# Encoder trunk: the pooled branch kept features-first, from its product to the output projection

### What is the reference?

```python
def pool_mixer(u, pool_w, pool_scale):          # u: (B, L, 256)
    ...                                         # mean over a window, minus u, for 4 groups of 64
        outs.append(jnp.einsum('blc,cd->bld', mixed, pool_w[gi]))
    return jnp.concatenate(outs, axis=-1) * pool_scale

# in the layer, x: (B, L, 1024)
y_pool = pool_mixer(u, pool_w[l], pool_scale[l])                           # 256 features
y_mlstm = mlstm_mixer(q, k, v, o, gates, gate_b[l], mh_norm_g[l])          # 768 features
x = x + jnp.matmul(jnp.concatenate([y_pool, y_mlstm], axis=-1), w_out[l])  # (1024, 1024)
x = x + expert_choice_ffn(rmsnorm(x, norm2_g[l]), w_router[l], w_gate[l], w_up[l], w_down[l])
```

### What was edited?

The pooled branch's products swap their operands: the pooling weights are stationary and the features-first activations stream through, so that each bank receives features by tokens. The result goes to a DRAM tensor of its own, 256 features by 1408 tokens. The projection loads its two blocks of a tile straight as stationary operands and transposes only the other six. The load of these blocks waits for the last product of the tile that used the buffer before. ScalarE's copy of the first four blocks takes only the two that remain. The counts of five `warm` calls and one `keep_busy` call change as well, three of the `warm` calls go altogether.

```diff
-    y_d = nc.dram_tensor("mixer_out", (T, Y_W), F32, kind="Internal").ap()
+    y_d = nc.dram_tensor("mixer_out", (T, PAIR), F32, kind="Internal").ap()
+    pool_d = nc.dram_tensor("pool_features", (2 * P, T), F32, kind="Internal").ap()
...
         def load_y(sp, n):
             i = ORDER_B[n]
             if n >= 2:
                 multiplied(sp, ("yT", n - 2, 1))
-            sp.dma_start(y_t[n % 2], y_d[i * P:(i + 1) * P, :]).then_inc(y_in[n % 2], 16)
+            sp.dma_start(y_t[n % 2][:, D_POOL:Y_W], y_d[i * P:(i + 1) * P, :]).then_inc(y_in[n % 2], 16)
+
+        def load_pool(sp, n):
+
+            if n >= 2:
+                multiplied(sp, ("wo", n - 2, 1))
+            pooled = y_t[n % 2][:, 0:D_POOL].rearrange("p (j t) -> p j t", j=2)
+            sp.dma_start(pooled, pool_d.rearrange("(j p) t -> p j t", p=P)[:, :, tile_cols(ORDER_B[n])]).then_inc(y_in[n % 2], 16)
...
-                            sp.dma_start(y_d[:, j * P:(j + 1) * P].rearrange("(i p) n -> p i n", p=P),
-                                         ypool[j].rearrange("p (i n) -> p i n", n=P)).then_inc(ypool_out, 16)
+                            sp.dma_start(pool_d[j * P:(j + 1) * P, :], ypool[j]).then_inc(ypool_out, 16)
...
                 for n in range(2):
                     load_y(sp, n)
+                    load_pool(sp, n)
                     load_x3(sp, n)
...
                     if n + 2 < NT:
                         load_y(sp, n + 2)
                         load_x3(sp, n + 2)
+                        load_pool(sp, n + 2)
...
-                warm(13, 5)
+                warm(11, 5)
                 token_factors(0)
-                warm(14, 5)
+                warm(11, 5)
...
                 gate_rows(NT - 2)
-                warm(3, 5)
                 gate_rows(NT - 1)
...
                 def gate_columns():
-                    warm(6, 5)
                     pe.wait_ge(rows_ready, 1)
...
                                 for g in range(3):
                                     b = bank(("po", j, g))
-                                    for a in range(4 * g, min(4 * g + 4, NT)):
-                                        c = (a - 4 * g) * P
-                                        last = pe.matmul(ps[b][:, c:c + P], src[:, tile_cols(a)], pw[:, j, :], start=True, stop=True)
-                                    last.then_inc(full[b], 1)
+                                    lo, hi = 512 * g, min(512 * g + 512, T)
+                                    pe.matmul(ps[b][:, 0:hi - lo], pw[:, j, :], src[:, lo:hi], start=True, stop=True).then_inc(full[b], 1)
                     tokens_by_block(p, 0, 4 + 4 * p)
-                    if p == 0:
-                        warm(4, 5)
...
-                        for k in range(4):
+                        for k in range(D_POOL // P if name == "yT" and h == 0 else 0, 4):
                             last = pe.transpose(ps[b][:, k * P:(k + 1) * P], source(4 * h + k), ident[:, :])
...
                 def transpose_y(n):
-                    pe.wait_ge(y_in[n % 2], 16 * (n // 2 + 1))
+                    pe.wait_ge(y_in[n % 2], 32 * (n // 2 + 1))
...
+                def mixer(n, k):
+
+                    return (y_t if k * P < D_POOL else yT_t)[n % 2][:, k * P:(k + 1) * P]
...
                     for k in range(KT):
-                        last = pe.matmul(ps[b][:, :], yT_t[n % 2][:, k * P:(k + 1) * P], wout[:, k, 512 * h:512 * h + 512],
+                        last = pe.matmul(ps[b][:, :], mixer(n, k), wout[:, k, 512 * h:512 * h + 512],
                                          start=k == 0, stop=k == KT - 1)
...
                 soft_affinities(2)
-                keep_busy(38, ("ix", 0))
+                keep_busy(35, ("ix", 0))
```

More of the change, by code:

```diff
@@ L560, in _ @@
                         sp.wait_ge(y_scaled, 1)
-                        sp.dma_start(y_d[:, D_POOL:D_POOL + PAIR].rearrange("(i p) n -> p i n", p=P),
+                        sp.dma_start(y_d.rearrange("(i p) n -> p i n", p=P),
                                      area("og", NT * PAIR).rearrange("p (i n) -> p i n", i=NT)).then_inc(y_out, 16)
@@ L1102, in _, with move @@
                         last_norm(p)
-                def move(key, out, parts=P, w=512):
+                def move(key, out, parts=P, w=512, at=0):
                     multiplied(act, key)
-                    act.activation(out, ps[plan[key][0]][0:parts, 0:w], ACT.Copy).then_inc(free[plan[key][0]], 1)
+                    act.activation(out, ps[plan[key][0]][0:parts, at:w], ACT.Copy).then_inc(free[plan[key][0]], 1)
                 def halves(name, n, slots):
                     for h in range(2):
-                        move((name, n, h), slots[n % 2][:, 512 * h:512 * h + 512])
+                        lo = D_POOL if name == "yT" and h == 0 else 512 * h
+                        move((name, n, h), slots[n % 2][:, lo:512 * h + 512], at=lo - 512 * h)
                 def exponentials(part):
@@ L2013, in project @@
                             for g in range(QUARTERS):
-                                last = pe.matmul(ps[b][g * TAIL:(g + 1) * TAIL, 0:w], yT_t[n % 2][:, k * P:k * P + TAIL],
+                                last = pe.matmul(ps[b][g * TAIL:(g + 1) * TAIL, 0:w], mixer(n, k)[:, 0:TAIL],
                                                  wout[:, k, 512 * h + g * w:512 * h + (g + 1) * w], start=k == 0, stop=k == KT - 1)
```

### What does the profiler show before the change?

One profiled execution on the slowest core, in us unless ns is written; L12 is line 12 of the kernel. 1 busy time (PEld: TensorE's weight loads), 2 busy tenths in 40 slices (PEclk: granted clock), 3 DMA queues, 4 the chain that ended last, 5 costly groups with the idle time before them and its releaser, 6 DMA issues.

```text
span 1766.1 us, 25121 instructions
## 1 busy us (share of the span) xinstructions
PE 1735.0 (98%) x10359; PEld 1403.2 (79%) x10359; DVE 420.5 (24%) x987; ACT 383.8 (22%) x890; POOL 298.4 (17%) x330
## 2 busy tenths in 40 slices
PE   9999999999999999999999999999999999999996
PEld 5556556855555774555899999999999999999996
DVE  4562113621020560069201101011010110101105
ACT  3335224332131533455000000000000000000005
POOL 0080022520101253443000010100101001010010
PEclk9999999999999999999999999999999999999998
DMA  9211012321110535534577676876859758587585
GB/s 297 78 51 52 20 36 76 90 89 36 36 39 18 163 101 182 177 99 154 197 251 278 214 250 232 294 250 211 279 205 310 261 187 283 212 307 255 181 278 227
DMA packets 178721, 307.28 MB, mean 174 GB/s; under 512 B 11068, under 2 KB 63468, under 8 KB 178528
## 3 DMA queue, kind: packets, MB, share of 16 engines
q1 hardware_dynamic: 171408, 283.30, 46.5%
q0 software_dynamic: 7248, 23.09, 5.2%
HBM read 275.02 MB, written 31.35 MB: 173 GB/s over the span
## 4 chain that ended last, share of the span: by engine, by line
PE 95%; ACT 1%; DVE 1%; DMA 1%; issue 1%; SPq 0%; POOL 0%; DVEq 0%; ACTq 0%; POOLq 0%
PE bank L2118 32%; PE bank L2138 16%; PE bank L1890 12%; PE bank L1867 9%; PE bank L2019 8%; PE bank L1801 3%; PE bank L1837 2%; PE bank L1953 2%; PE bank L1934 1%; PE bank L1849 1%; PE bank L1846 1%; PE bank L1845 1%; PE bank L2162 1%; PE bank L2093 1%; PE bank L1972 1%; PE bank L1943 1%
## 5 line engine op out<-in xcount | busy, mean ns | idle before, releaser
L2118 PE MATMUL bank<-arena 128*128 128x164 f32 x4096 | 579.7, 303 | 0.3 <-DVE arena L1658 0.3
L2118 PEld LDWEIGHTS bank<-arena 128*128 128x128 f32 x4096 | 571.8, 190 | 0.5 <-DVE arena L1658 0.5
L2138 PE MATMUL bank<-arena 128*128 128x164 f32 x2048 | 296.4, 303 | 0.4 <-DVE arena L1669 0.4
L2138 PEld LDWEIGHTS bank<-arena 128*128 128x128 f32 x2048 | 286.7, 190 | 0.6 <-DVE arena L1669 0.6
L1890 PE MATMUL bank<-arena 128*128 128x512 f32 (+1 forms) x576 | 214.0, 534 | 0.0
L1890 PEld LDWEIGHTS bank<-arena 128*128 128x128 f32 x576 | 110.0, 191 | 102.5 <-issue 92.7
L1669 DVE TENSOR_TENSOR arena<-bank,arena 128x328 f32<-128x328 f32 x64 | 32.0, 500 | 655.8 <-ACT arena L1241 655.8
L821 POOL DMA_INDIRECT residual<-arena,cur_scatter x30 | 44.9, 1497 | 691.3 <-DVE arena L1678 633.8
L1867 PE MATMUL bank<-arena 128*128 128x384 f32 x480 | 155.7, 485 | 0.0
L1241 ACT ACTIVATE arena<-bank 128x328 f32<-128x328 f32 x64 | 28.4, 443 | 558.5 <-PE bank L2118 558.5
L2019 PE MATMUL bank<-arena 128*128 128x512 f32 x320 | 146.0, 599 | 0.8 <-issue 0.8
(11 more groups left out here) (273 smaller groups left out, 1504.2 us busy)
## 6 DMA issues: line engine op xcount, KB each, us to landing
arena<-in_w_up SPq DMA_DIRECT2D x32, 2048.0 KB, 14.7
arena<-in_w_down SPq DMA_DIRECT2D x32, 2048.0 KB, 10.3
arena<-in_w_gate SPq DMA_DIRECT2D x32, 2048.0 KB, 8.3
arena<-in_w_in SPq DMA_DIRECT2D x7, 1536.0 KB, 6.5
arena<-in_x_sample SPq DMA_DIRECT2D x14, 512.0 KB, 5.9
arena<-x_features_first SPq DMA_DIRECT2D x11, 512.0 KB, 7.8
arena<-decay_rows SPq DMA_DIRECT2D x22, 256.0 KB, 4.6
arena<-state_rows SPq DMA_DIRECT2D x44, 128.0 KB, 4.0
```

The costliest lines, as they stand in the source:

```text
L2118: last = pe.matmul(ps[2 * w + fp % 2][:, a * SLOTS:(a + 1) * SLOTS], ring[2 * (fp // 2) + w][:, k, f * P:(f + 1) * P], xeT[:, k, SIDE[side ...
L2138: last = pe.matmul(to, ring[4 + dp // 2][:, k, dt * P:(dt + 1) * P], hidT[:, k, :], start=k == 0, stop=k == KT - 1)
```

### How long did it take before?

| what | value |
|---|---|
| median of 3 runs | 1764.13 us |
| lowest, highest | 1763.55, 1764.77 us |
| the profiled execution, its time | 1767.92 us |
| the profiled execution, its span | 1766.1 us |
| TensorE busy | 1735.0 us, 98% |
| VectorE, ScalarE, GpSimd busy | 24%, 22%, 17% |
| output projection, its products (L2019) | 146.0 us |
| all transpositions for it and the router (L1972) | 22.9 us |
| mean granted TensorE clock | 0.995 of full speed |

### Faster or slower?

Change in run time: +0.55%.

| | before | changed |
|---|---|---|
| median of 7 runs | 1764.77 us | 1775.9 us |
| lowest, highest | 1763.55, 1767.82 us | 1771.08, 1779.33 us |
| ratio, 95% interval | | 1.0055, 1.0042 to 1.0068 |
| the profiled execution, its time and span | 1767.92, 1766.1 us | 1774.73, 1772.9 us |
| mean granted clock of the profiled execution | 0.995 | 0.992 |

The changed kernel is slower by 0.55%, some 10 us (11.1 us between the medians). Its runs also scatter over 8 us, and the longer ones have the lower mean clock: 0.993 in the run of 1771.08 us, 0.992 at 1773.95, 0.991 at 1775.9 and 0.990 at 1779.33. In the 13 runs of the kernel before that stood beside the first experiments it is 0.994 to 0.997.

The account below looks back on a forecast made before the run. TensorE was taken to bound the kernel where the change acts, busy for 98% of the span. 1764.1 less 5.4 of gains plus 5.5 of waits made about 1764.2 us; predicted 1764.0, range 1759.5 to 1768.0.

Parts of the forecast that it names:

- The wait at the short tile: Short tile's projection: pooled load issued about 790.9 lands about 795, a 5 us stall, some 0.5 taken back from ScalarE's wait.
- the last tile: Projection of the last tile, whose loads leave late as well: about 1 us more.
- the wait is paid in full: Late pooled loads in the output projection: TensorE sets the last addition, so 5.5 us are paid in full.
- 2.2 us of gain for the identity products taken out: Ahead of gate columns and keys, work behind them starts at once: 2.2 of 2.66 us gained; others give nothing.
- The six ahead of the gate columns: Identity products ahead of the gate columns, 1.50 us, with work behind them that starts at once.
- The four ahead of the keys: Identity products ahead of the keys, 1.16 us, with work behind them that starts at once.
- The transpositions: Output projection: two of 16 dropped in each of 11 tiles, 22 at 0.13 us each, 2.9 us gained.
- The pooled products: Pooled branch: 22 pairs of passes taking 5.1 us become six wide ones at 4.8, 0.3 us less.

Follow-up runs that it names:

- the first experiments: Four kernels run together: changed kernel with early pooled loads 1765.07 us, identity products restored 1783.53, short tile's wait filled 1781.94, early loads plus identity products 1775.57.

### Why was the prediction wrong?

The prediction was 1764.0 us, no change, in a range of 1759.5 to 1768.0. Measured were 1775.9 us against 1764.77. The main cause of the loss is the late load of the pooled blocks at the short tile: TensorE stood idle for 5.06 us and then ran 6 us at half clock. With these blocks loaded early into buffers of their own, and nothing else undone, the kernel took 1765.07 us, against 1765.46 for the kernel before beside it.

- **The wait at the short tile was foreseen and rightly sized:** 5.5 us net. The prediction said that the pooled load goes out behind the residual's rows and lands about 5 us after the short first half is over, and costs about 1 us at the last tile. The trace has 5.06 and 0.75 us, and a wait of 0.4 us for ScalarE behind them is gone, 5.4 net. It also held that the wait is paid in full although VectorE ranks beside it: the start of the ranked indices moved from 845.41 to 850.59 us, though the projection had started 0.9 us earlier.
- **The step that failed first: the wait was charged as idle time alone,** and the lower clock behind it at nothing. Behind it the granted clock was 0.50 for 6 us; 14 transpositions took 3.25 us for 1.75, and 64 narrow products 3.30 for 1.96, 2.84 us more. With 20 unread identity products in the gap and the load just as late, both ran at full speed. So a wait of 5.1 us cost 7.9. With the identity products of the kernel before put back and the load still late it was nearly the same: a wait of 5.38 us, then 3.25 us for the 14 transpositions and 2.62 for the 64 products. The profile of the kernel before had a small case of this. Behind idle times of 1.17 and 0.49 us the clock (the third number from the end) is 0.83:

```profile
570.00:580.00 10.00, 8.33 (x93) 5.21 (x93) 1.16 (x3) 4.79 (x15) 0.00 (x0) 0.83 0.55 206
```

- **The second: 2.2 us of gain for the identity products taken out.** They were read as work with other work right behind it. But what followed would have waited. The six ahead of the gate columns took 1.50 us, and a wait of 1.56 us for ScalarE took their place, for 0.23 before: from the start of this stretch (145.75 us before, 145.10 after) to the first product behind the gate columns it was 4.07 us and is 3.93. The four ahead of the keys gave nothing: a wait of 1.17 us took their place, and it is 2.70 us from the narrow products to the keys both times. A product that fills a gap has no idle time behind it just because it fills it. The new gap may also let the clock fall: from the keys to the transpositions behind the second round of state products it was 4.4 us and is 6.0, with the clock down at 283 us. Of the four profiles without these four products two have that drop, of the four with them none.
- **The transpositions were a little over-sized:** 22 of them gave 2.4 us, not 2.9. The records of a group overlap: a tile's eight took 1.04 us, its six take 0.82. The pooled products gave 0.2 us of the 0.3.
- **The sum with the measured terms:** the transpositions -2.4, the pooled products -0.2, the identity products -0.1, the waits +5.8, the half clock behind the first +2.8, the wait for ScalarE that is gone -0.4: +5.5 us. The two profiles agree, where the change acts: from the first transposition of the projection to the ranked indices it was 190.3 us and is 196.5, 6.1 more, for 5.8 without the two terms ahead of it.
- **The rest of the 11.1 us between the medians** is not in this pair of profiles: their spans differ by 6.8 us, as the one execution took 3.2 us over its median and the other 1.2 under. The changed one has drops of the clock behind the keys at 283 us (1.5 us) and at 860 us (from the ranked indices to the end it is 922.3 us for 920.7), the one before has the drop at 570 us instead, worth 1.6. The mean clocks point to what is missing: 0.9959 on average over 13 runs of the kernel before, 0.9913 over the seven of the changed one. A stretch at half clock lowers the mean by half its share of the span and costs half its length, so the difference of 0.0046 stands for some 8.2 us of 1770, of which some 3.3 fall at the short tile; the other 4.9 would bring the sum to 10.4. That is an estimate, and where those drops lie was not traced. With the pooled blocks loaded early the average is 0.9947, though the identity products are out there too, which suggests that most of them hang on the late loads and not on the products.
- **What held by luck.** The change takes 192 entries out of TensorE's program ahead of the loop over the experts. At this place the loop fetches no program anew, as before (43 packets of instructions both times). With 84 of the entries put back, as the 21 identity products, the kernel took 1783.53 us, 8 more; with the early loads as well 1775.57, and with 108 further entries of unread work 1766.79. The two slower ones fetched 97 packets, and TensorE waited 1.2 to 1.8 us at the head of each of six rounds. The prediction did not think of this; it would have been a term of about 10 us.

### What carries over to other kernels?

When a transposition is dropped and its source is read straight by the products, the source's buffer is held longer and its load starts later: look at the shortest step of the pipeline, not the usual one, and give the block a buffer of its own. Charge a wait of TensorE of some 5 us with the half clock behind it (2.8 us here), and take identity products for idle time in disguise unless a run without them shows otherwise. Before an edit ahead of a long hardware loop is judged by its time, compare the packets of the instruction queue: between two variants that differ there, some 9 us were the loop's and not the edit's.

### What did the hardware show that was not expected?

- The time of the loop over the experts depended on how many instructions stand ahead of it. Counted from the kernel before, TensorE's program is 192 entries shorter, equal, or 64 longer with 43, 43 and 44 packets of instructions and at most 0.4 us of waits at the heads of the rounds; it is 108 or 112 shorter with 97 packets, and a round takes 114.0 us for 112.0. Where the borders lie wasn't measured.
- Both waits of over 5 us at the short tile were followed by the half clock (5.06 us in the changed kernel, 5.4 us with the identity products put back). Idle times under two microseconds were followed by it in some executions and not in others. Before the keys of the second pair of heads, TensorE is idle for 1.17 and 0.49 us in the kernels before and after alike; the clock fell behind them in the profile before and not in the one after.
- Narrow products of 32 x 96 that all use the same columns of the array, and write the same part of a bank, took 85 ns a pass (54 in 4.64 us), against 24 ns for those of the same size that go round the four column groups (192 in 4.6 us, in the kernel before).
